# Attention inside a fused 8-core network: the order of the steps in query blocks 1 and 2

## The chip, the cores and the metric

One Trainium2 chip. The program runs on all 8 cores, each with its own data. The metric is the device time in microseconds of the slowest core, so a change counts only as far as it shortens the core that ends last.

## The reference, cut to what matters

Four layers; layers 0 and 2 begin with attention, layers 1 and 3 with a convolution module, and each ends with an MLP. The change lies in the attention of layers 0 and 2. A latent token sits on a grid of 16 rows by 64 columns. A query row attends to 8 key rows (a clamped window), to 16 columns of each, with a bias that depends on the offset, and beside that to 256 cached context tokens:

```python
s_loc = jnp.einsum('brjqhd,brjkhd->bhrjqk', qg, kb) * scale + bias[None]
s_ctx = jnp.einsum('brjqhd,blhd->bhrjql', qg, k_ctx) * scale
p = jax.nn.softmax(jnp.concatenate([s_loc, s_ctx], axis=-1), axis=-1)
o = einsum(p[..., :n_loc], vb) + einsum(p[..., n_loc:], v_ctx)
```

The softmax is a sum over all its keys, so the keys may be taken in any order.

## The kernel before

The program is written out by hand. A planner, `make_plan`, appends jobs to one list for each engine, in the order in which that engine works through them; the semaphores say only who waits for whom. Nothing reorders a list afterwards.

Attention works on eight pairs of heads, `hp` 0 to 7. Keys are taken in chunks of 128 (two grid rows), queries in blocks of 256 (four grid rows, `blk` 0 to 3), and two more blocks (4 and 5) hold prompt tokens. `unit_steps(blk)` says how a block is cut into steps. A step fills two PSUM banks, one for each head of the pair, with up to 512 score columns. Block 1 needs chunk 0 for two query rows, chunks 1, 2 and 3 for all four, chunk 4 for three and chunk 5 for one; block 2 is its mirror. So each of them has four steps: `ctx` (the cached context), and three `own` steps, which hold two chunks, three chunks and a single chunk. The first two of these are 512 columns wide, the single chunk 128.

Each step passes through four engines' jobs:

- `scores` (TensorE, L1150) into PSUM banks `2*(k%2)` and the next one. It waits until the step two before has left these banks.
- `biased` (VectorE, L1514), one instruction for each chunk of an own step: adds the bias table and moves the scores to one of two buffers `zb`. The last of them frees the banks. It waits for the exponential of the own step two before, which empties its `zb`.
- `probs` (ScalarE): the exponential, from `zb` (L1339), or straight from PSUM for a `ctx` step (L1345) or a prompt step (L1348), where it frees the banks itself.
- `values` (TensorE, L1178 and L1181): weighted values and the sum of weights.

After a block's last step ScalarE forms the reciprocal of the sum (`sums`, L1356 and L1361) and VectorE multiplies (`finish`, L1522).

There are 16 steps for each pair of heads: block 0 has steps 0 to 2, block 1 steps 3 to 6, block 2 steps 7 to 10, block 3 steps 11 to 13, and blocks 4 and 5 one each. (For the last pair the prompt blocks come first.) The loop at L679 takes two steps at a time. I call one turn a pass and name it by its odd `s`: pass 3 issues the scores of steps 4 and 5, then the values of steps 1 and 2; pass 5 the scores of 6 and 7 and the values of 3 and 4; pass 7 the scores of 8 and 9 and the values of 5 and 6; and so on. At the end of a pass TensorE gets a stretch of projections for later head pairs (`stream`, L1115), which asks for nothing from this softmax: 18 matrix instructions in a pass for `hp` 0 to 3, 12 for `hp` 4 and 5, 10 or 12 for `hp` 6, some 22 (output projections) for `hp` 7. VectorE empties each finished projection from PSUM (L1499, L1433; L1484 for an output projection), queued behind the pass's `biased` and `finish`.

On ScalarE the two exponentials of a pass are queued by `ready = sorted(...)`, L699: a `ctx` step's goes ahead of an own step's.

Of the kernel before, what the change touches and what calls it, by code (L numbers as in the profile page):

```python
# [101 lines left out]
def chunk_rows(c):  # L102
    out = []
    for rq in range(16):
        rs = row_start(rq)
        if rs <= 2 * c + 1 and rs + 7 >= 2 * c:
            out.append(rq)
    return out
# [168 lines left out]
def unit_steps(blk):  # L277

    if blk >= 4:
        return [("pair", [(kc, kc * 256) for kc in range(2)], 512)]  # L280
    out = [("ctx", [(lc, lc * 256) for lc in range(2)], 512)]
    rows = {c: [r for r in chunk_rows(c) if blk * 4 <= r < blk * 4 + 4] for c in range(8)}
    for chunks in (((0, 1), (2, 3)), ((1, 2), (3, 4, 5), (0,)), ((5, 6 - 2), (3, 6, 7), (2,)), ((4, 5), (6, 7)))[blk]:
        o, ent = 0, []
        for c in chunks:
            ent.append((c, rows[c][0], len(rows[c]), o))
            o += 64 * len(rows[c])
        assert o <= 512
        out.append(("own", ent, o))
    assert sorted(e[0] for st in out[1:] for e in st[1]) == [c for c in range(8) if rows[c]]  # L290
    return out


def make_plan():
    p = Plan()
    at = p.at
# [205 lines left out]
    def attention(l, arriving=None, room=None):  # L502
        i = l // 2
# [46 lines left out]
        def oprod(fch, t, lo=0, hi=8, ctx=None):  # L550
            def evac(b):
                residual("o", l, fch // 4, fch % 4, t, fch, 16, b, ctx, 4)
                if ctx is None:
                    stored = [at["kv_store", p.n["stage"] - 1 - m] for m in range(4)]
                    p.add("act", "squares", "sq_early", (l, fch), at["resid", "o", l, 0, fch, t], stored)
                    at["sq", l, 1, fch, t] = at["sq_early", l, fch]
                    if 0 < fch < 7:
                        p.add("pool", "presum_pool", "presum", (l, 1, fch, t), None, None, None)
            return group("oprod", (l, fch, t), pieces["o", fch // 4], at["att_out", i, 7, 4 * t // 2 + 1], lo, hi, evac)
# [38 lines left out]
        def ada_now():  # L598
            if ("ada", 0) in pieces and pieces["adas"]:
                n, la, ja = pieces["adas"].pop(0)  # L600
                b, freed = p.bank(6, 8)
                p.add("pe", "products", "ada", (la, ja), n, b, freed)
                p.drop_piece(n)
                if p.place[n] == 5 and len(pieces["adas"]) > 2:
                    p.load_piece(5, ("products", p.count["products"]))
                p.freed[b] = p.add("dve", "mods", "mods", (la, ja), b)
                if ja in (3, 9):
                    p.add("dve", "mods", "coef", (la, ja // 6))
        pieces["adas"] = [pieces["ada", m] for m in range(6)] if l == 0 else []

        steps = []
        for hp in range(8):
            for blk in (0, 1, 2, 3, 4, 5) if hp < 7 else (4, 5, 0, 1, 2, 3):
                kinds = unit_steps(blk)
                for m, (kind, ent, width) in enumerate(kinds):
                    steps.append({"hp": hp, "blk": blk, "kind": kind, "ent": ent, "width": width,
                                  "first": m == 0, "last": m == len(kinds) - 1})
# [6 lines left out]
        def scores(k):  # L624
            st = steps[k]
            b = 2 * (k % 2)
            p.add("pe", "products", "scores", (i, k), st, b, (p.freed[b], p.freed[b + 1]))
            if st["kind"] == "own":
                st["z"] = p.turn("z")
                for e in range(len(st["ent"])):  # L630
                    p.freed[b] = p.add("dve", "biased", "biased", (i, k, e), st, b, st["z"])

        def probs(k):
            st = steps[k]
            b = 2 * (k % 2)
            if st["kind"] == "own":
                p.add("act", "probs", "probs", (i, k), st, b, st["z"])
                p.n["z_slot", st["z"]] = ("probs", i, k)
            else:
                p.freed[b] = p.add("act", "probs", "probs", (i, k), st, b, None)  # L640
            p.freed[b + 1] = p.freed[b]

        def values(k):
            st = steps[k]
            p.add("pe", "products", "pv", (i, k), st, p.freed[st["bank"]] if st["first"] else None)

        def sums(k):
            st = steps[k]
            key = (i, st["hp"], st["blk"])
            if ("recip_at", st["bank"]) in p.n:  # L650
                p.n[("recip_before",) + key] = p.n["recip_at", st["bank"]]
            p.n["recip_at", st["bank"]] = ("att_out",) + key
            p.add("act", "recip", "sumln", key, k, st)
            p.add("act", "recip", "recip", (i, st["hp"], st["blk"]), st)

        def finish(k):
            st = steps[k]
            p.freed[st["bank"]] = p.add("dve", "att_out", "att_out", (i, st["hp"], st["blk"]), st)

        def stream_of(hp):  # L660
            out = []
            if hp < 6:
                if hp == 0:
                    out += [proj(1, 1, 1, 6, 8), proj(0, 1, 1, 6, 8), proj(0, 1, 2, 6, 8), proj(1, 1, 2, 6, 8)]
                else:
                    out += [proj(1, hp + 1, 1, 6, 8), proj(0, hp + 1, 1, 6, 8), proj(0, hp + 1, 2, 6, 8),
                            proj(1, hp + 1, 2, 6, 8)]
                out += [vprod(1, blk, 6, 8) for blk in range(3 * hp, 3 * hp + 3)] if hp < 4 else []
                out += [proj(0, hp + 2, 0, 6, 8), proj(1, hp + 2, 0, 6, 8)]
            elif hp == 6:  # L670
                out += [proj(0, 7, 2, 6, 8), proj(1, 7, 2, 6, 8), proj(1, 7, 1, 6, 8), proj(0, 7, 1, 6, 8)]
            return out
# [6 lines left out]
        for k in range(1, 128, 2):  # L679
            hp, s = divmod(k, 16)  # L680
            if s == 1:
                assert not stream
                stream = stream_of(hp)
                done, begin, total = 0, 0, 8 * len(stream)
                span = 16 if hp < 6 else 12
                pos = 0
            if (hp, s) in ((1, 3), (1, 11), (3, 3), (4, 3), (5, 3), (6, 3)):
                ada_now()
            if hp == 7 and s == 5:
                stream = [oprod(fch, 2, 6, 8) for fch in range(8)]  # L690
                begin, span, total, done = 4, 12, 64, 0
            if k < 127:
                scores(k + 1)
                scores(k + 2)
            for n in (k - 2, k - 1):
                if n >= 0:
                    values(n)
            ended = [n for n in (k - 2, k - 1) if n >= 0 and steps[n]["last"]]
            ready = sorted((n for n in (k + 1, k + 2) if n < 128), key=lambda n: steps[n]["kind"] == "own")  # L699
            for n in ready[:1]:  # L700
                probs(n)
            for n in ended:
                sums(n)
            for n in ready[1:]:
                probs(n)
            for n in ended:
                finish(n)
            if stream:
                want = min(total, -(-total * (s - begin + 1) // span))
                while done < want:  # L710
                    mm = min(want - done, 8 - pos)
                    stream[0](pos, pos + mm)
                    pos += mm
                    done += mm
                    if pos == 8:
                        stream.pop(0)
                        pos = 0
            if s == 15:
                if hp + 2 < 8:
                    p.add("pool", f"ld_tab{hp % 2}", "tab", (i, hp + 2), at["biased", i, k - 2, 1], by=16)  # L720
                if hp == 3:
                    p.drop_piece(pieces["v", 1])
                if hp % 2 == 0:
                    p.drop_piece(pieces["qk", hp // 2])
# [199 lines left out]
    for l in range(DEPTH):  # L924
        if l % 2 == 0:
            attention(l, ctx0 if l == 0 else None, room)
        else:
            conv(l)
        mlp(l, (2, 0, 1) if l % 2 == 0 else (0, 1, 2))
# [961 lines left out]
```

## Time and profile before

| | |
|---|---|
| time before, median of 3 runs | 2391.0 us (2389.86 to 2394.23) |
| the profiled execution, its own time | 2396.57 us |
| its span on the slowest core (core 0) | 2395.0 us |
| spans of the 8 cores | 2383.9 to 2395.0 us |
| TensorE matmul busy, of the span | 2282.3 us, 95% |
| VectorE busy | 1502.9 us, 63% |
| ScalarE busy | 1310.4 us, 55% |
| step loop of layer 0 | from about 101 to 330 us |
| step loop of layer 2 | from about 1265 to 1482 us |

Busy is the time in which an engine has an instruction in flight. A share of the whole span says little about a stage: what a stage waits for is read from its own stretch.

### The profile page before, as it was taken

The page shows a single profiled execution, that of the slowest core. Times are in us where ns is not written, and L with a number is a line of the kernel's source. Part 1 is how long each engine was busy: PE and PEld are TensorE (multiplying, and loading weights), DVE is VectorE, ACT ScalarE, POOL GpSimd, SP SyncE. Part 2 cuts the span into 40 slices and gives each one's busy share as a digit, 9 for nine tenths or more (in the row PEclk, how much of TensorE's full clock was granted, in tenths as well). Part 3 has the DMA queues.
Part 4 walks back from the last instruction along what each step waited for, and adds up shares of the span by engine and source line. Part 5 has one row for each costly group of instructions (what it writes and reads, how often), then busy time and mean ns, then how long its engine had stood idle before and what let it go on. Part 6 is the DMA issues. An engine that isn't in the chain of part 4 may idle for free.

```text
span 2395.0 us, 43618 instructions; the slowest of 8 cores (2383.9 to 2395.0 us)
## 1 busy us (share of the span) xinstructions
PE 2282.3 (95%) x15708; PEld 1107.5 (46%) x15708; DVE 1502.9 (63%) x2080; ACT 1310.4 (55%) x2086; POOL 318.9 (13%) x451
## 2 busy tenths in 40 slices
PE   3899899999999999999999998999999999999997
PEld 1355544444445534444445554444444454444443
DVE  1567667778456688779356776787855657632335
ACT  3456777657253577558245677764735346620324
POOL 1211131000002041100011112200000113100000
PEclk9899999999999999999999999999999999999999
DMA  9865518666224207686234451466632330322322
GB/s 198 181 137 132 111 24 159 111 116 108 45 44 83 57 11 121 112 150 106 53 84 111 106 106 28 81 111 109 115 62 41 78 67 19 62 46 52 53 53 106
DMA packets 74219, 212.56 MB, mean 89 GB/s; under 512 B 7436, under 2 KB 13708, under 8 KB 73880
## 3 DMA queue, kind: packets, MB, share of 16 engines
q0 software_dynamic: 49168, 169.30, 40.3%
q1 hardware_dynamic: 24840, 40.46, 5.0%
q8 instruction: 130, 2.13, 0.4%
q14 instruction: 81, 0.66, 0.1%
HBM read 332.73 MB, written 31.48 MB: 152 GB/s over the span
## 4 chain that ended last, share of the span: by engine, by line
PE 85%; DVE 5%; issue 3%; ACT 3%; DMA 3%; POOL 1%; SPq 0%; ACTq 0%; DVEq 0%; another core or an unknown queue 0%; POOLq 0%
PE ps L1066 63%; PE ps L1115 11%; PE ps L1199 3%; PE ps L1150 2%; DVE scr L1514 2%; PE ps L1178 2%; DMA ring<-wall 2%; PE ps L1181 2%; PE ps L1089 1%; DVE big L1609 1%; DMA scr<-big 1%; DVE xTs L1484 0%; SPq L1791 0%; ACT scr L1348 0%; ACT scr L1356 0%
## 5 line engine op out<-in xcount | busy, mean ns | idle before, releaser
L1066 PE MATMUL ps<-hTs,ring 128*128 128x512 bf16 x4160 | 908.7, 380 | 7.3 <-ACT hTs L1419 7.3
L1066 PE MATMUL ps<-big,ring 128*128 128x512 bf16 x3072 | 667.0, 379 | 0.0
L1066 PEld LDWEIGHTS ps<-hTs,ring 128*128 128x128 bf16 x4160 | 407.0, 98 | 499.2 <-issue 14.7
L1066 PEld LDWEIGHTS ps<-big,ring 128*128 128x128 bf16 x3072 | 300.5, 98 | 362.3
L1484 DVE SCALAR_TENSOR_TENSOR xTs<-ps,mod,xTs 128x512 f32<-128x512 f32 x288 | 212.9, 748 | 265.3 <-PE ps L1066 250.8
L1490 DVE TENSOR_TENSOR big<-big 128x512 bf16<-128x512 f32 x384 | 263.2, 692 | 171.0 <-ACT big L1329 165.6
L1329 ACT ACTIVATE big<-ps 128x512 f32<-128x512 f32 x384 | 224.4, 590 | 257.8 <-PE ps L1066 216.5
L1284 ACT ACTIVATE scr<-xTs 128x512 bf16<-128x512 f32 x184 | 112.3, 624 | 245.3 <-DVE xTs L1484 216.7
L1514 DVE SCALAR_TENSOR_TENSOR scr<-ps,vecs_s,scr 128x512 f32<-128x512 f32 (+1 forms) x320 | 194.8, 664 | 37.6 <-PE ps L1150 37.0
L1339 ACT ACTIVATE scr<-scr 128x1024 bf16<-128x1024 f32 (+1 forms) x160 | 147.1, 919 | 114.6 <-DVE scr L1514 114.6
L1115 PE MATMUL ps<-hTs,ring 128*64 128x512 bf16 (+1 forms) x1408 | 192.7, 390 | 10.3 <-DMA ring<-wall 5.5
L1274 ACT ACTIVATE ada_first<-ada_first 128x1024 f32<-128x1024 f32 x144 | 152.0, 1056 | 88.7 <-DVE ada_first L1458 70.3
L1274 ACT ACTIVATE big<-big 128x1024 f32<-128x1024 f32 x144 | 152.0, 1056 | 76.5 <-DVE big L1458 73.5
L1458 DVE TENSOR_TENSOR ada_first<-big,scond_r 128x1024 f32<-128x1024 bf16 x144 | 175.4, 1218 | 17.6 <-DMA big<-wada 17.5
L1633 POOL DMA_DIRECT2D ring<-wall x97 | 69.6, 718 | 836.5 <-PE ps L1066 638.6
L1458 DVE TENSOR_TENSOR big<-big,scond_r 128x1024 f32<-128x1024 bf16 x144 | 175.4, 1218 | 0.0
L1475 DVE TENSOR_TENSOR scr<-xTs,ps 128x512 f32<-128x512 f32 x216 | 138.7, 682 | 45.5 <-ACT ps L1305 43.5
L1320 ACT ACTIVATE hTs<-scr,mod,coef 128x512 bf16<-128x512 f32 x192 | 142.0, 804 | 42.0 <-DVE scr L1475 41.9
L1115 PEld LDWEIGHTS ps<-hTs,ring 128*64 128x64 bf16 (+1 forms) x1408 | 88.0, 111 | 80.3 <-issue 24.2
L1178 PE MATMUL ps<-scr,big 128*64 128x256 bf16 (+3 forms) x1024 | 116.9, 272 | 5.7 <-issue 3.2
L1181 PE MATMUL ps<-scr,onesb 128*64 128x256 bf16 (+3 forms) x1024 | 112.1, 266 | 0.0
L1150 PE MATMUL ps<-big 64*128 64x256 bf16 (+3 forms) x1024 | 82.5, 265 | 29.6 <-DVE scr L1514 17.2
(106 smaller groups left out, 1911.3 us busy)
## 6 DMA issues: line engine op xcount, KB each, us to landing
ring<-wall POOLq DMA_DIRECT2D x97, 1024.0 KB, 10.3
big<-wada POOLq DMA_DIRECT2D x72, 512.0 KB, 6.5
kTo<-big SPq DMA_DIRECT2D x48, 256.0 KB, 3.9
vo<-big SPq DMA_DIRECT2D x48, 256.0 KB, 2.5
scr<-tabs POOLq DMA_DIRECT2D x16, 736.0 KB, 8.1
big<-wall POOLq DMA_DIRECT2D x7, 1024.0 KB, 20.8
yT<-scr SPq DMA_DIRECT2D x24, 256.0 KB, 2.1
xTs<-xT POOLq DMA_DIRECT2D x2, 2048.0 KB, 52.5
```

The source lines that it names most:

```text
L1066: ins = e.matmul(ps[b], lhsT=wv[:, kc, fc * fw:(fc + 1) * fw], rhs=src[:, kc, t * 512:(t + 1) * 512], start=(kc == 0), stop=(kc == nk - 1))
L1115: ins = e.matmul(ps[b][side * cols:(side + 1) * cols, :], lhsT=lhs[:, o + side * cols:o + (side + 1) * cols], rhs=rhs, start=(kc == 0), st ...
L1178: e.matmul(ps[b][64 * par:64 * par + 64, c0:c0 + n], lhsT=src[:, c, h * 64:(h + 1) * 64], rhs=pt[:, par, o:o + n], start=first, stop=True, ...
L1181: ins = e.matmul(ps[b][64 * par:64 * par + 64, 256 + c0:256 + c0 + n], lhsT=ones_b[:, 0:64], rhs=pt[:, par, o:o + n], start=False, stop=Tr ...
L1274: e.activation(out=ada_p[r % 2], in_=ada_p[r % 2], func=AF.Copy, accum_out=ada_acc[:, j % 2, 2 * (h % 2) + c, s_:s_ + 1]).then_inc(sems["a ...
L1320: e.activation(out=hT[:, c, t * 512:(t + 1) * 512], in_=ntmp[m % 3][:, :], func=AF.Identity, scale=coefs[l % 2][:, k, c, s_:s_ + 1], bias= ...
L1329: e.activation(out=relu_t[u % 3][:, :], in_=ps[b], func=AF.Relu).then_inc(sems["relu"], 1)
L1339: e.activation(out=pT[k % 4][:, :, 0:n], in_=zb[z % 2][:, :, 0:n], func=AF.Exp).then_inc(sems["probs"], 1)
L1458: e.tensor_tensor(out=ada_p[r % 2], in0=ada_w[h % 2][:, c, :], in1=scond_r[:, s_, :], op=ALU.mult).then_inc(sems["ada_mul"], 1)
L1484: e.scalar_tensor_tensor(out=out, in0=in0, scalar=mods[l % 2][:, g0 + fch, s_:s_ + 1], in1=out, op0=ALU.mult, op1=ALU.add).then_inc(sems[" ...
L1490: e.tensor_tensor(out=hid[:, (j % 4) * 4 + fc, t * 512:(t + 1) * 512], in0=relu_t[u % 3][:, :], in1=relu_t[u % 3][:, :], op=ALU.mult).then ...
L1514: e.scalar_tensor_tensor(out=zb[z % 2][:, :, o:o + n], in0=two[:, :, o:o + n], scalar=V("gate", 1, c * 4 + blk), in1=tab[hp % 2][:, :, o0: ...
```

## The change

The single-chunk step of blocks 1 and 2 now comes first among their own steps and the full two-chunk step last; the three-chunk step keeps its place. The second hunk replaces a fixed place (`k - 2`, entry 1) by "the last own step among the latest five", since block lists may end differently; for every `hp` at which it is used (0 to 5) that is step 13 with its second entry, as before.

```diff
-    for chunks in (((0, 1), (2, 3)), ((1, 2), (3, 4, 5), (0,)), ((5, 6 - 2), (3, 6, 7), (2,)), ((4, 5), (6, 7)))[blk]:
+    for chunks in (((0, 1), (2, 3)), ((0,), (3, 4, 5), (1, 2)), ((2,), (3, 6, 7), (5, 4)), ((4, 5), (6, 7)))[blk]:
...
-                    p.add("pool", f"ld_tab{hp % 2}", "tab", (i, hp + 2), at["biased", i, k - 2, 1], by=16)
+                    n = max(n for n in range(k - 4, k + 1) if steps[n]["kind"] == "own")
+                    last_biased = at["biased", i, n, len(steps[n]["ent"]) - 1]
+                    p.add("pool", f"ld_tab{hp % 2}", "tab", (i, hp + 2), last_biased, by=16)
```

On VectorE, in `hp` 4 of layer 0, from pass 3 to pass 11 the list was this (L1514 is `biased`, one chunk for each instruction; `x3` are three in a row; L1522 is `finish`; L1499 and L1433 empty projections):

```order
L1514 SCALAR_TENSOR_TENSOR scr<-ps,vecs_s,scr 128x2x256 x3
L1514 SCALAR_TENSOR_TENSOR scr<-ps,vecs_s,scr 128x2x192
L1514 SCALAR_TENSOR_TENSOR scr<-ps,vecs_s,scr 128x2x64
L1522 TENSOR_TENSOR big<-ps,scr 128x256
L1499 COPY big<-ps 128x512
L1514 SCALAR_TENSOR_TENSOR scr<-ps,vecs_s,scr 128x2x128
L1433 TENSOR_SCALAR big<-ps 128x512
L1514 SCALAR_TENSOR_TENSOR scr<-ps,vecs_s,scr 128x2x256 x3
```

and is now this, at the same place (all lines of the file below the second hunk are two higher, so L1516 is `biased`, L1524 `finish`):

```order
L1516 SCALAR_TENSOR_TENSOR scr<-ps,vecs_s,scr 128x2x128
L1516 SCALAR_TENSOR_TENSOR scr<-ps,vecs_s,scr 128x2x256
L1516 SCALAR_TENSOR_TENSOR scr<-ps,vecs_s,scr 128x2x192
L1516 SCALAR_TENSOR_TENSOR scr<-ps,vecs_s,scr 128x2x64
L1524 TENSOR_TENSOR big<-ps,scr 128x256
L1501 COPY big<-ps 128x512
L1516 SCALAR_TENSOR_TENSOR scr<-ps,vecs_s,scr 128x2x256 x2
L1435 TENSOR_SCALAR big<-ps 128x512
L1516 SCALAR_TENSOR_TENSOR scr<-ps,vecs_s,scr 128x2x128
```

Pass 3 had five `biased` and pass 5 one; now they have four (one of them small) and two. `finish` and the emptying of projections keep their places between them.

On TensorE, in pass 5 of the same head pair, the rows from the scores to the stream were (L1150 `scores`, L1178 and L1181 `values`, L1115 the stream; rows of the same two forms that repeat are left out):

```order
L1150 MATMUL ps<-big 128x128 x2
L1150 MATMUL ps<-big 128x256 x4
...
L1178 MATMUL ps<-scr,big 64x256 x2
L1181 MATMUL ps<-scr,onesb 64x256 x2
L1115 MATMUL ps<-hTs,ring 64x512 x12
```

and now are

```order
L1152 MATMUL ps<-big 128x256 x8
L1180 MATMUL ps<-scr,big 64x256 x2
L1183 MATMUL ps<-scr,onesb 64x256 x2
...
L1180 MATMUL ps<-scr,big 64x128 x2
L1183 MATMUL ps<-scr,onesb 64x128 x2
L1117 MATMUL ps<-hTs,ring 64x512 x12
```

The scores of the full step have moved from pass 3 into pass 5, and the small step's values from pass 7 into pass 5. On ScalarE, `hp` 4, passes 3 and 5, the list before was

```order
L1339 ACTIVATE scr<-scr 128x1024 x2
L1356 ACTIVATE scr<-ps 128x256
L1361 ACTIVATE scr<-scr 128x256
L1339 ACTIVATE scr<-scr 128x1024
L1345 ACTIVATE scr<-ps,vecs_s 128x1024
L1339 ACTIVATE scr<-scr 128x2x128
```

(the first of the two in its first row still belongs to pass 1), and now is

```order
L1341 ACTIVATE scr<-scr 128x1024
L1341 ACTIVATE scr<-scr 128x2x128
L1358 ACTIVATE scr<-ps 128x256
L1363 ACTIVATE scr<-scr 128x256
L1341 ACTIVATE scr<-scr 128x1024
L1347 ACTIVATE scr<-ps,vecs_s 128x1024
L1341 ACTIVATE scr<-scr 128x1024
```

The small exponential stands first in pass 3, and a full one stands behind the context's in pass 5. The lists of GpSimd and of the DMA queues are unchanged.

## Rows read from the trace of the kernel before

**Rows 1.** Waits of TensorE, 100 to 340 us (layer 0): us in total, times, longest.

```profile
PE ps L1150 <- DVE scr L1514: 9.7, 15, 1.3
PE ps L1150 <- ACT scr L1348: 4.5, 5, 2.1
```

**Rows 2.** The same view, layer 2 (from 1250 us): in total, times, longest.

```profile
PE ps L1150 <- DVE scr L1514: 7.5, 16, 1.2
```

**Rows 3.** Timeline of TensorE, layer 0, hp 4: start, length, instruction; scores only.

```profile
228.41 0.61 PE L1150 MATMUL ps<-big 64*128 64x256 bf16 x10
...
231.24 0.23 PE L1150 MATMUL ps<-big 64*128 64x128 bf16 x2
231.97 0.40 PE L1150 MATMUL ps<-big 64*128 64x256 bf16 x4 [0.51 <-DVE scr L1514]
...
234.59 0.61 PE L1150 MATMUL ps<-big 64*128 64x256 bf16 x10
...
237.11 0.23 PE L1150 MATMUL ps<-big 64*128 64x128 bf16 x2
...
240.78 0.61 PE L1150 MATMUL ps<-big 64*128 64x256 bf16 x8
...
244.22 0.40 PE L1150 MATMUL ps<-big 64*128 64x256 bf16 x4 [0.54 <-DVE scr L1514]
```

**Rows 4.** Timeline of VectorE, the same head pair: end of pass 1 to pass 5.

```profile
226.02 1.40 DVE L1514 SCALAR_TENSOR_TENSOR scr<-ps,vecs_s,scr 128x512 f32<-128x512 f32 x2
...
228.98 2.85 DVE L1514 SCALAR_TENSOR_TENSOR scr<-ps,vecs_s,scr 128x512 f32<-128x512 f32 x5 [0.23 <-PE ps L1150]
232.42 0.42 DVE L1522 TENSOR_TENSOR big<-ps,scr 128x256 bf16<-128x256 f32 x1 [0.59 <-ACT scr L1361]
232.76 0.68 DVE L1499 COPY big<-ps 128x512 f32<-128x512 f32 x1
233.36 0.47 DVE L1514 SCALAR_TENSOR_TENSOR scr<-ps,vecs_s,scr 128x256 f32<-128x256 f32 x1
```

**Rows 5.** Timeline of ScalarE, the same head pair, passes 3 and 5.

```profile
230.48 1.06 ACT L1339 ACTIVATE scr<-scr 128x1024 bf16<-128x1024 f32 x1 [1.68 <-DVE scr L1514]
231.44 0.36 ACT L1356 ACTIVATE scr<-ps 128x256 f32<-128x256 f32 x1
...
233.17 1.10 ACT L1345 ACTIVATE scr<-ps,vecs_s 128x1024 bf16<-128x1024 f32 x1
234.17 0.40 ACT L1339 ACTIVATE scr<-scr 128x256 bf16<-128x256 f32 x1
```

**Rows 6.** Timeline of TensorE, layer 0, hp 2 (18-instruction stream): scores.

```profile
171.29 0.61 PE L1150 MATMUL ps<-big 64*128 64x256 bf16 x10
...
174.77 0.63 PE L1150 MATMUL ps<-big 64*128 64x128 bf16 x6
...
185.11 0.61 PE L1150 MATMUL ps<-big 64*128 64x256 bf16 x8
```

**Rows 7.** Timeline of TensorE, layer 0, hp 6: scores of passes 3 and 11.

```profile
279.82 0.61 PE L1150 MATMUL ps<-big 64*128 64x256 bf16 x10
...
292.18 0.61 PE L1150 MATMUL ps<-big 64*128 64x256 bf16 x8
```

**Rows 8.** Timeline of TensorE, layer 0, hp 7 (22-instruction stream).

```profile
309.51 0.30 PE L1178 MATMUL ps<-scr,big 128*64 128x256 bf16 x2 [0.71 <-ACT scr L1339]
...
319.64 0.58 PE L1150 MATMUL ps<-big 64*128 64x128 bf16 x6
...
324.01 0.61 PE L1150 MATMUL ps<-big 64*128 64x256 bf16 x8
```

**Rows 9.** Timeline of TensorE, layer 2, hp 4: passes 3 to 11.

```profile
1381.60 0.63 PE L1150 MATMUL ps<-big 64*128 64x256 bf16 x10
1382.97 0.30 PE L1178 MATMUL ps<-scr,big 128*64 128x256 bf16 x2 [0.19 <-ACT scr L1339]
...
1394.12 0.61 PE L1150 MATMUL ps<-big 64*128 64x256 bf16 x8
```

## The prediction

> **What bounds the kernel now.** The page gives TensorE 95% of the span, so outside its gaps nothing can be gained by reordering. I therefore read the waits of TensorE first, for the two stretches of attention alone. The largest is the same in both layers: the scores (L1150) wait for VectorE's `biased` (L1514), 9.7 us in 15 places in layer 0 and 7.5 us in 16 places in layer 2 [rows 1, 2]. The second, for ScalarE's exponentials of prompt steps (L1348), is 4.5 us in layer 0 [rows 1]; it lies in passes 15 and in the prompt blocks of the last head pair, which the change does not touch.
>
> Then the timeline of TensorE over one head pair, hp 4 of layer 0. I read the start of each pass's scores and take differences. Pass 3 starts at 228.41 and pass 5 at 231.24: 2.83 us, with no wait in it. Pass 5 lasts to 234.59, 3.35 us; in it the scores of step 7 could only start at 231.97, behind VectorE. Pass 7 lasts 2.52 us to 237.11, and pass 9 3.67 us to 240.78 [rows 3]. Both long passes are the ones that follow a pair of steps with five `biased`.
>
> The timeline of VectorE shows why. In pass 3 its five `biased` run from 228.98 for 2.85 us, to 231.83, and the scores of step 7 start 0.14 us later [rows 3, 4]. In pass 5 there is a single small one of 0.47 us [rows 4]. VectorE is not full over the head pair; its work for the scores comes in lumps of five and one, and TensorE waits for the lump of five because its own work in a pass (2.83 us) is shorter than start delay plus 2.85 us. Of a lump of four that ends in block 3 it waits too (0.54 us at 244.22) [rows 3].
>
> **What an unhindered pass costs.** A full pass takes 2.83 us with a stream of 12 matrix instructions [rows 3] and 3.48 us with 18 (171.29 to 174.77) [rows 6], so an instruction of the stream is worth 0.65/6 = 0.108 us. A pass whose values hold the small step takes 2.52 us, 0.31 less [rows 3]. The small step's scores have half as many matrix instructions as its values, so a pass with its scores should be about 0.15 shorter: 2.68 us (12) or 3.33 us (18). This 0.15 is an estimate from the 0.31. So pass 5 of hp 4 lost 3.35 - 2.68 = 0.67 us and pass 9 lost 3.67 - 2.68 = 0.99 us.
>
> The bracketed idle time says only 0.51 for the wait in pass 5 [rows 3]. The Trainium skill (Perfetto Trace Analysis, section "Tensor Engine Instruction (MATMUL, LD_WEIGHTS)") says that the end of a matmul in a profile is an estimate worked out from its size. Taken at the bracket, pass 5 would be worth a quarter less than by its start times, and the whole sum below about 12 us. The start times are what I go by, since they need no modelled end.
>
> **The change, part by part.** Nothing is added or removed: the same instructions of the same sizes, on all engines, so the price of every single one stays. What moves is this. The full step's scores, `biased` (two, 1.40 us [rows 4]) and exponential go from the first to the second of the two passes, and the small step's (0.47 us [rows 4], exponential 0.40 us [rows 5]) the other way. I work hp 4 through, with time 0 at the start of pass 3.
>
> Pass 3: the small `biased` starts at about 0.4 and the three-chunk ones follow. Five took 2.85; without the first two (1.40 less an overlap of 0.08) the three-chunk step is 1.5, and with the small one ahead 1.9. They end at 2.3 instead of 3.4. Pass 3 itself is 2.68 long. Step 7's scores, due at about 2.9, find their banks free: the wait of 0.67 is gone.
> Pass 5: VectorE has first the `finish` (0.42) and a projection (0.68) [rows 4], which follow the reciprocal and end at about 3.6; then the two full `biased` to 5.0. Pass 5 is 2.52 long (it has the small values now) and ends at 5.2, so step 8's scores wait for nothing. ScalarE does the context's exponential (1.10) [rows 5] from 3.5 to 4.6 and the full own step's (1.06) [rows 5] from 5.1 to 6.15.
> Pass 7: the values of step 6 are reached at 5.2 + 0.9 = 6.1 and can start at 6.25. This is a new wait, about 0.15 to 0.2 us. `biased` of step 9 also waits for this exponential, as it needs its buffer, and ends at 7.8; step 11's scores are due at 8.2.
> Pass 9 is like pass 5, with no wait, and a second new wait of about 0.1 comes in pass 11. There VectorE's lump of four for block 3 sets the pace anyway, counted from the start of pass 11, so that one costs nothing, nor do the 0.31 us by which pass 11 becomes longer.
>
> Passes 3 to 9 of hp 4: now 12.37 us (228.41 to 240.78) [rows 3]; afterwards 2.68 + 2.52 + 2.68 + 2.52 = 10.40, with 0.2 of new wait 10.6. Gain 1.75 us. The other head pairs by the same reading:
>
> - hp 0 to 3, 18 instructions: passes 3 to 9 of hp 2 take 13.82 us (171.29 to 185.11) [rows 6]; unhindered 3.33 + 3.17 + 3.33 + 3.17 = 13.0, and 0.31 comes back in pass 11, where nothing absorbs it here. Gain 0.5 each, 2.0 in a layer. The new wait has 0.65 us more room here, so 0.
> - hp 5 is taken as hp 4: 1.75.
> - hp 6, 10 to 12 instructions: 12.36 us now [rows 7]; afterwards 2.46 + 2.30 + 2.68 + 2.30 = 9.74, and 0.6 for new waits (step 8's scores come 0.4 before VectorE is done at 5.15, and 0.2 for values). Gain 2.0.
> - hp 7, 22 instructions: here the pass from 319.64 to 324.01 takes 4.37 us [rows 8] against 3.33 + 4 x 0.108 = 3.76: VectorE reaches the output projection late, behind the five. Gain 0.6.
> - Layer 0: 2.0 + 1.75 + 1.75 + 2.0 + 0.6 = 8.1 us.
> - Layer 2: hp 4 takes 12.52 us for the same passes [rows 9], with a wait of step 2's values that stays (0.2); gain 1.7. The rest as in layer 0: 8.0 us.
>
> Sum: 16.1 us. After the step loops comes work in which TensorE waits for no other engine, so an earlier start there is an earlier end. The second hunk names the same event as before: 0.
>
> The profiled execution took 2396.57 us, so its counterpart would take 2380.5. It lies 5.6 above the median of the runs, 2391.0; the gain counts from there: 2374.9, rounded **2375**.
>
> **The unknown: a full own step's exponential behind the context's.** The trace has this place only once per head pair (steps 2 and 3). There it costs 0.19 us in layer 2 with a stream of 12 [rows 9], and nothing at that place with 18. The dearest wait of values for an exponential is 0.71 [rows 8]. I take 0.2, as the place is the same kind. It counts in 12 places (two passes, hp 4 to 6, two layers). At 0 the gain would be 19 us, at 0.7 about 9.
>
> **Rivals.**
> *The wait moves and nothing is gained.* What TensorE saves at the banks it waits for the exponential instead, by 1.2 us or more in each of the 12 places: within 0.2% of 2391. Against it: the exponential would have to end at 7.3 in my schedule, not 6.15, with ScalarE idle before it. 0.06.
> *Half is given back.* The new waits are near 0.7, or the hp 0 to 3 share does not come: 6 to 9 us, about 2384. For it: projections may reach VectorE just ahead of the two full `biased`. 0.08.
> *Slower, by the score buffer.* The three-chunk `biased` of pass 7 waits for the exponential of the full step, which now stands behind the context's; VectorE keeps its order, so all its later work stands too, projections as well. Before, a small exponential (0.40) stood there, ending 1.0 after the context's start. This turns the sign if that exponential ends over 1.6 us later than I have it, so that each of 28 places costs over 0.6; at 0.8 it would be 2398. Nothing near it is in the rows. 0.03.
> *The change does nothing to the slowest core.* All cores run one program, and a difference between cores (11 us in this execution) comes from elsewhere. Counted in the first rival.
> The forecast, 10 to 20 us gained: 0.83.
>
> **How the numbers follow.** The forecast's cases cover 2371 to 2381. The range must leave out no more than 2 in 10: 2370 to 2384 takes in the half-gain case in part. A measurement of this kernel tells about 0.2% (4.8 us) from no change. Faster by more than that: 0.83 + 0.07 = 0.90; the same 0.07; slower 0.03.
>
> **What would show it.** In the trace after: the waits of scores for `biased` fall from 9.7 to about 4 us in layer 0, since those at block 3 and in the last head pair's blocks stay; in hp 4 of layer 0 the bracket at step 7's and step 11's scores is gone, and passes 3 to 9 take about 10.6 us; a small new wait of L1180 for L1341 appears in pass 7. The wait for the prompt exponentials stays near 4.5. The prediction is wrong if pass 7 takes over 3.3 us in hp 4, or if passes 5 and 9 are as long as before.

## The result, and the profile after

| | |
|---|---|
| time after, median of 21 runs | 2375.4 us |
| time before, median of 21 runs on the same chip | 2393.8 us |
| ratio, 95% interval | 0.9934 [0.992, 0.9947] |
| in us | -15.8 [-12.7, -19.1] |
| predicted | 2375 us (2370 to 2384), 16.1 us gained |

Some runs of either kernel take 2 to 18% longer, with the cores of a die at a lower granted clock; the medians here are of all runs, while ratios and intervals leave those runs out, so the gain is 15.8 us and not the 18.4 us between the medians.

I read the profile after in the same order as that before. First the page of core 7, its head and its busy line: the 8 cores take 2363.9 to 2374.3 us, and the busy times of the three engines are within 0.7% of those before. The number of instructions, 43618, is the same. Of the 20.7 us by which this core's span is shorter than that of core 0 before, 13.1 are idle time of TensorE; the other 7.6 are in its busy time, which rests on modelled ends.

```profile
span 2374.3 us, 43618 instructions; the slowest of 8 cores (2363.9 to 2374.3 us)
PE 2274.7 (96%) x15708; PEld 1107.8 (47%) x15708; DVE 1506.4 (63%) x2080; ACT 1319.3 (56%) x2086; POOL 318.3 (13%) x451
```

Then the waits of TensorE after, core 7, 100 to 340 us (layer 0): us in total, times, longest.

```profile
PE ps L1152 <- ACT scr L1350: 4.5, 5, 2.1
PE ps L1152 <- DVE scr L1516: 3.1, 7, 1.1
PE ps L1117 <- issue: 2.2, 1, 2.2
```

And 1240 to 1480 us (layer 2), same core:

```profile
PE ps L1180 <- ACT scr L1341: 1.6, 4, 0.8
PE ps L1152 <- DVE scr L1516: 1.3, 6, 0.3
```

The wait of scores for `biased` fell from 9.7 to 3.1 us in layer 0 and from 7.5 to 1.3 in layer 2 [rows 1, 2]; the one for prompt exponentials stayed at 4.5. Over the eight cores the wait for `biased` was 8.2 to 11.7 us in layer 0 (95 to 345 us) and is now 1.4 to 4.3. Cores differ mostly in the first wait of the step loop: 1.14 us of the 3.1 here, at 102.59.

Timeline of TensorE after, core 7, hp 4 of layer 0: the scores that open passes 3, 5, 7, 9 and 11, and both pairs of pass 13, to be laid beside [rows 3].

```profile
223.58 0.45 PE L1152 MATMUL ps<-big 64*128 64x128 bf16 x8
...
226.25 0.61 PE L1152 MATMUL ps<-big 64*128 64x256 bf16 x8
...
228.76 0.45 PE L1152 MATMUL ps<-big 64*128 64x128 bf16 x8
...
231.67 0.61 PE L1152 MATMUL ps<-big 64*128 64x256 bf16 x8
...
234.17 0.61 PE L1152 MATMUL ps<-big 64*128 64x256 bf16 x8
...
237.07 0.39 PE L1152 MATMUL ps<-big 64*128 64x256 bf16 x4
237.62 0.40 PE L1152 MATMUL ps<-big 64*128 64x256 bf16 x4 [0.15 <-DVE scr L1516]
```

Eight instructions now run as one group in every pass of blocks 1 and 2, where two and four stood apart with a bracket between them. By start times the passes take 2.67, 2.51, 2.91 and 2.50 us, together 10.59 instead of 12.37 [rows 3].

VectorE of the same stretch, beside [rows 4]:

```profile
223.99 1.93 DVE L1516 SCALAR_TENSOR_TENSOR scr<-ps,vecs_s,scr 128x256 f32<-128x256 f32 x4
226.18 0.42 DVE L1524 TENSOR_TENSOR big<-ps,scr 128x256 bf16<-128x256 f32 x1 [0.26 <-ACT scr L1363]
226.52 0.68 DVE L1501 COPY big<-ps 128x512 f32<-128x512 f32 x1
227.12 1.40 DVE L1516 SCALAR_TENSOR_TENSOR scr<-ps,vecs_s,scr 128x512 f32<-128x512 f32 x2
```

One lump of 2.85 us has become 1.93 and 1.40. But look at `finish` (L1524) too: before it started 4.0 us after pass 3 began (232.42 less 228.41) [rows 3, 4], now 2.6 us. The prediction hardly speaks of that; the experiments show that the gain needs it too.

### The profile page after: what moved, and what is told of

The parts are those of the page before. It is cut to its first block, busy times and chain, and to the rows that moved or that the text cites. A ratio compares the mean times of both kernels' runs of the same rounds, so it can differ in the third digit from the quotient of the medians.

```text
span 2374.3 us, 43618 instructions; the slowest of 8 cores (2363.9 to 2374.3 us)
## 1 busy us (share of the span) xinstructions
PE 2274.7 (96%) x15708; PEld 1107.8 (47%) x15708; DVE 1506.4 (63%) x2080; ACT 1319.3 (56%) x2086; POOL 318.3 (13%) x451
## 3 DMA queue, kind: packets, MB, share of 16 engines
q8 instruction: 130, 2.13, 0.4%
## 4 chain that ended last, share of the span: by engine, by line
PE 88%; issue 3%; DVE 3%; DMA 3%; ACT 3%; POOL 1%; SPq 0%; another core or an unknown queue 0%; DVEq 0%; ACTq 0%; POOLq 0%
PE ps L1068 64%; PE ps L1117 13%; PE ps L1180 3%; PE ps L1201 2%; PE ps L1152 2%; PE ps L1183 2%; DMA ring<-wall 2%; PE ps L1091 1%; DVE big L1611 1%; DMA scr<-big 1%; DVE scr L1516 0%; ACT scr L1341 0%; SPq L1793 0%; ACT scr L1350 0%; DVE xTs L1486 0%
## 5 line engine op out<-in xcount | busy, mean ns | idle before, releaser
L1516 DVE SCALAR_TENSOR_TENSOR scr<-ps,vecs_s,scr 128x512 f32<-128x512 f32 (+2 forms) x320 | 195.9, 664 | 37.8 <-PE ps L1152 34.9
L1347 ACT ACTIVATE scr<-ps,vecs_s 128x1024 bf16<-128x1024 f32 x64 | 71.2, 1113 | 70.0 <-PE ps L1152 43.5
```

Of the source, the lines that this page charges most:

```text
L1516: e.scalar_tensor_tensor(out=zb[z % 2][:, :, o:o + n], in0=two[:, :, o:o + n], scalar=V("gate", 1, c * 4 + blk), in1=tab[hp % 2][:, :, o0: ...
```

## The experiments

Each was timed against the kernel before on the same chip; line numbers can be shifted by two or more. "hp 4" always means passes 3 to 9 of hp 4 in layer 0, by start times: 12.37 us before, 10.59 after.

**1 and 2. Which part of the order matters?** Both edits are to the tuples of blocks 1 and 2: in the first only the wide steps change places, in the second the small step goes to the middle.

```diff
-((1, 2), (3, 4, 5), (0,)), ((5, 6 - 2), (3, 6, 7), (2,))
+((3, 4, 5), (1, 2), (0,)), ((3, 6, 7), (5, 4), (2,))     # first
+((1, 2), (0,), (3, 4, 5)), ((5, 4), (2,), (3, 6, 7))     # second
```

> The changed kernel, but in blocks 1 and 2 the three-chunk step comes first, the two-chunk step second and the single-chunk step last: only the two large steps are exchanged against the kernel before. Theory (the lump: what counts is how many biased instructions stand between the scores of two passes): passes 3 and 7 still have five biased, so passes 5 and 9 of head pair 4 in layer 0 stay near 3.35 and 3.67 us and the time stays within 0.1% of before. Rival (what helps is that the two-chunk step no longer comes first, or that the bank of the second step is freed in another order): 4 us or more of the 16 come with this exchange.

Measured: 1.0002 [0.9993, 1.0011]; hp 4 has the waits of before. The order of the wide steps counts for nothing, within 0.1%; a pair with both of them lumps five `biased`, whichever is first.

> The changed kernel, but with the single-chunk step in the middle: two chunks, one, three. Theory (lump): passes 3 and 7 now have three biased (about 1.8 us) and passes 5 and 9 three (about 1.5 us), as even as in the changed kernel, so the gain is the same, ratio to before 0.993 to 0.994, with passes 3 to 9 of head pair 4 in layer 0 at 10.4 to 10.8 us. Rival (the single-chunk step must come first, since its exponential and its bank are then out of the way for the sums of the block before; or the full two-chunk step must come last): half the gain or less.

Measured: **1.0027 [1.0017, 1.0037], slower**, though five and one had become three and three. That the lump alone makes the wait, which is how my prediction argued, falls here. TensorE, core 5, hp 4 of that kernel (the scores of passes 3, 5, 7, 9 and 11, and one wait of values):

```profile
227.67 0.45 PE L1152 MATMUL ps<-big 64*128 64x256 bf16 x6
...
230.34 0.61 PE L1152 MATMUL ps<-big 64*128 64x256 bf16 x10
...
234.30 0.45 PE L1152 MATMUL ps<-big 64*128 64x256 bf16 x6 [0.82 <-DVE scr L1516]
...
235.45 0.30 PE L1180 MATMUL ps<-scr,big 128*64 128x256 bf16 x2 [0.47 <-ACT scr L1341]
...
237.31 0.61 PE L1152 MATMUL ps<-big 64*128 64x256 bf16 x10
...
240.92 0.61 PE L1152 MATMUL ps<-big 64*128 64x256 bf16 x8 [0.71 <-DVE scr L1516]
```

ScalarE of the same stretch:

```profile
229.75 1.06 ACT L1341 ACTIVATE scr<-scr 128x1024 bf16<-128x1024 f32 x1 [1.68 <-DVE scr L1516]
230.71 0.37 ACT L1358 ACTIVATE scr<-ps 128x256 f32<-128x256 f32 x1
231.17 0.42 ACT L1363 ACTIVATE scr<-scr 128x256 f32<-128x256 f32 x1
```

and VectorE:

```profile
228.25 1.80 DVE L1516 SCALAR_TENSOR_TENSOR scr<-ps,vecs_s,scr 128x512 f32<-128x512 f32 x3 [0.23 <-PE ps L1152]
231.69 0.42 DVE L1524 TENSOR_TENSOR big<-ps,scr 128x256 bf16<-128x256 f32 x1 [1.64 <-ACT scr L1363]
232.03 0.68 DVE L1501 COPY big<-ps 128x512 f32<-128x512 f32 x1
232.63 1.53 DVE L1516 SCALAR_TENSOR_TENSOR scr<-ps,vecs_s,scr 128x512 f32<-128x512 f32 x3
```

Read from the bottom: the next three `biased` start only at 232.63, although their scores, begun at 230.34, are shown as done by 230.95. In front of them stands `finish`, for which VectorE idles 1.64 us. It waits for the reciprocal, and that stands on ScalarE behind a full exponential, which itself had to wait for `biased`. `finish` starts 4.0 us after pass 3 began (231.69 less 227.67), as in the kernel before; there only one small `biased` stood behind it, here three do. ScalarE was idle for 1.68 us before that exponential. The sums began at 230.71; with nothing ahead of them, as in experiment 6 below, they begin 1.6 us after the pass does, which would be 229.27 here. The Trainium skill (Perfetto Trace Analysis, section "Tensor Engine Instruction (MATMUL, LD_WEIGHTS)") notes that these two engines work strictly in order, and the trace agrees: nothing passed the waiting `finish`. In the changed kernel the exponential ahead of the sums is the small one (0.42 us), and it is ready early.

**3 and 4. One block at a time.** New order in block 1 alone, then in block 2 alone.

```diff
+((0,), (3, 4, 5), (1, 2)), ((5, 4), (3, 6, 7), (2,))     # block 1 alone
+((1, 2), (3, 4, 5), (0,)), ((2,), (3, 6, 7), (5, 4))     # block 2 alone
```

> New order in block 1 alone. Worked through as in the prediction: pass 5's wait goes, pass 7 gets 0.3 us longer (full values) and by that much the wait of pass 9 for its five biased shrinks. Head pair 4 of layer 0: passes 3 to 9 take 11.4 us (12.4 before, 10.6 with both). Head pairs 0 to 3 gain 0.5 each. Over both layers about 10.8 us, ratio 0.9955. Rival (the two blocks' gains simply add, each by the wait that it removes): 0.67 of 1.66 in head pair 4, so 6 us, ratio 0.9975.

Measured: 0.9958 [0.9945, 0.9972], hp 4 11.37 us.

> New order in block 2 alone. By the hand schedule head pair 4 of layer 0 takes 11.1 to 11.2 us for passes 3 to 9, head pairs 0 to 3 gain 0.35 each, both layers about 11 us, ratio 0.9953. With the block 1 alone run that sums to 22 us against 16 for both: each alone also feeds on the other's wait. Rival (gains add): 10 us here and 6 there.

Measured: 0.9941 [0.9928, 0.9955], hp 4 11.05 us. Either block alone removes its own wait, but together they save less (15.8 us) than the sum (10.1 + 14.1 us). In hp 4 it is 1.78 against 1.00 + 1.32 us, and most of that can be read: the change in block 1 alone also shortens the wait in block 2, to 0.44 us from 0.82 before, so that part is counted twice. TensorE, core 7, block 1 alone, passes 9 and 11:

```profile
231.18 0.23 PE L1152 MATMUL ps<-big 64*128 64x128 bf16 x2
231.85 0.40 PE L1152 MATMUL ps<-big 64*128 64x256 bf16 x4 [0.44 <-DVE scr L1516]
...
234.47 0.61 PE L1152 MATMUL ps<-big 64*128 64x256 bf16 x8
```

How the rest of the 8.4 us divides between such overlaps and the uncertainty of three ratios is not settled.

**5 and 6. The sums ahead of the exponentials.** These complete a table of two by two: lump even or not, sums early or late. In passes 3 and 7 `sums` is queued before the first own exponential; with the old tuples (5) and with those of experiment 2 (6).

```diff
+            early = s in (3, 7)
+            if early:
+                for n in ended:
+                    sums(n)
...
-            for n in ended:
-                sums(n)
+            if not early:
+                for n in ended:
+                    sums(n)
```

> The kernel before (old step order), but in passes 3 and 7 ScalarE does the sums of the block that has ended (and so the reciprocal) ahead of both exponentials of the pass, and no longer between them. This is the cell 'five biased in a lump, sums early'. Theory (two conditions: the lump of five itself is what TensorE waits for in the old order; late sums hurt only once the lump is gone): the banks of step 5 come free no earlier, so no change, within 0.15% of before, pass 5 of head pair 4 in layer 0 stays at 3.35 us. Rival (it was the sums, which stood behind a full exponential in the old order, that cost the time, and the lump nothing): most of the 16 us come from this edit alone, ratio near 0.994.

> The single-chunk step in the middle (as in e2, which took 0.27% longer than before), with the sums ahead of both exponentials in passes 3 and 7. The cell 'even lumps, sums early'. Theory (with the full step first its exponential of 1.06 us stands ahead of the sums; VectorE's multiplication by the reciprocal then comes late and holds up, in VectorE's list, the projection and the next biased behind it): passes 3 to 9 of head pair 4 in layer 0 fall from 13.25 us in e2 to 10.6 to 10.9, ratio to before 0.9935 to 0.995. Rival (it is the place of the three-chunk step, or the small step's bank, that spoils e2): no change against e2, ratio about 1.0025.

| ratio | sums behind a full exponential | sums early |
|---|---|---|
| five and one `biased` | 1 (before) | 1.0002 [0.9992, 1.0011] |
| three and three | 1.0027 [1.0017, 1.0037] | 0.996 [0.9947, 0.9972] |

Neither alone gains; both together do, but experiment 6 fell short of what I expected of it on both counts: 0.996 against 0.9935 to 0.995, and 11.07 us for hp 4 against 10.6 to 10.9. It saves 9.6 us, the change 15.8. The 0.48 us in hp 4 can be placed. The small values of block 2 lie in pass 11, outside the stretch (0.31), and pass 7, which holds small scores and small values, takes 2.73 us (230.56 to 233.29) where 2.37 would be due by the prediction's prices: 0.36 of wait, against 0.23 in pass 7 of the changed kernel. What the rest of the 6 us consists of was not traced further.

In experiment 6, core 4, hp 4 takes 11.07 us instead of the 13.25 of experiment 2, and VectorE's stall ahead of `finish` is 0.22 us instead of 1.64:

```profile
225.63 1.80 DVE L1521 SCALAR_TENSOR_TENSOR scr<-ps,vecs_s,scr 128x512 f32<-128x512 f32 x3 [0.23 <-PE ps L1157]
227.65 0.43 DVE L1529 TENSOR_TENSOR big<-ps,scr 128x256 bf16<-128x256 f32 x1 [0.22 <-ACT scr L1368]
227.99 0.68 DVE L1506 COPY big<-ps 128x512 f32<-128x512 f32 x1
228.60 1.53 DVE L1521 SCALAR_TENSOR_TENSOR scr<-ps,vecs_s,scr 128x512 f32<-128x512 f32 x3
```

The changed kernel reaches both conditions with one table: no lump of five (four and two), and only a small exponential in front of the sums. That these two are all that it does is not shown, as experiment 6 meets both and gains less.

**7. Where the gain sits.** The new order for hp 4 to 7 only (`unit_steps(blk, hp >= 4)`).

> The new order for head pairs 4 to 7 alone, the old one for 0 to 3. By the sum of the prediction head pairs 0 to 3 bring 0.5 us each in each layer, 4 of 16 in all; so this one should gain 12 us, ratio 0.995. Rival (the wide stream of 18 hides the waits altogether, and the start times misled): all 16 us, ratio 0.9935.

Measured: 0.9945 [0.993, 0.996], 13 us. So most of the gain is in these four head pairs, and a few us are left for hp 0 to 3, as in the sum; the intervals are too wide to size that rest.

**8 to 12. Beyond the change.** Experiment 9 is the changed kernel again, next to 10 to 12 on one chip. Experiment 8 takes the prompt exponentials, the largest wait now left, one pass apart:

```diff
+        for hp in range(7):
+            n = 16 * hp + 13
+            steps[n], steps[n + 1] = steps[n + 1], steps[n]
```

Experiment 10 empties, in passes 3 and 7 of hp 4 to 6, the projection one pass later, behind the next `biased`, to give pass 7 its 0.2 us back. Experiment 11 is 8 with hp 6's projections spread over all eight passes where six had them (`span = 16`); 12 is all three.

```diff
-                    evac(state["b"])
+                    if hold[0]:
+                        p.freed.stamp(state["b"])
+                        held_back.append(lambda: evac(state["b"]))
+                    else:
+                        evac(state["b"])
...
+            while held_back:
+                held_back.pop(0)()
...
+            hold[0] = 4 <= hp < 7 and s in (3, 7)
```

> The changed kernel, and beside it, for head pairs 0 to 6, the last step of block 3 and the first prompt block exchanged: passes 11 and 13 then hold one own and one prompt step each (two biased and two biased) where they held two own (four biased) and two prompt steps. The lump theory carried to block 3: the waits left there (0.15 to 0.23 us at the second scores of pass 13) and the one for a prompt exponential in pass 15 (0.38 us in head pairs 4 and 5, 1.08 in 6) go, 2 to 5 us less than the changed kernel in all, ratio to before 0.9915 to 0.993. Rival (the order of two exponentials of about 1 us each with the sums between them now delays the sums as in e2): no gain over the changed kernel, or a loss.

> The changed kernel again, as the measure for the three runs beside it. All theories: ratio to before 0.9925 to 0.9945.

> The changed kernel, but for head pairs 4 to 6 a projection that ends in pass 3 or 7 is emptied by VectorE behind the biased of the next pass and no longer ahead of them. Theory (the new wait of 0.2 us in pass 7 comes from VectorE, which starts the two full biased 0.3 us late, behind a projection; ScalarE is not the limit): the full step's exponential ends 0.3 us earlier, pass 7 of head pair 4 falls from 2.91 to 2.68 to 2.75 us; 1 to 2 us less than the changed kernel in all, which the timing may just not resolve. Rival (the exponential is late because the context's stands ahead of it in ScalarE): pass 7 stays at 2.9 us.

> The interleaved kernel of e8, and beside it head pair 6 spreads its projections over all eight passes (8 matrix instructions each) where it used six (10 or 12). Theory (TensorE's waits in passes 13 and 15 of head pair 6, 0.9 and 0.3 us in e8, come from having no stream to cover VectorE and ScalarE there): they shrink, passes 3 to 11 lose less than that, 1 to 2 us less than e8, 3 to 4 less than the changed kernel, ratio 0.992. Rival (the stream is only moved, and what is won at the end of head pair 6 is lost in its passes 3 to 9): the same as e8.

> All three together: the interleaved block 3, the stretched stream and the projection behind the biased. Theory: the gains add, 4 to 6 us less than the changed kernel, ratio to before 0.991 to 0.992. Rival (each works on the same short passes, as block 1 and block 2 did): no more than the better of e10 and e11.

| | ratio to before | median of all runs, us |
|---|---|---|
| 8, prompt steps apart | 0.9921 [0.9908, 0.9935] | 2374.9 |
| 9, changed kernel again | 0.9927 [0.9915, 0.9939] | 2378.5 |
| 10, projection behind | 0.994 [0.9927, 0.9953] | 2381.9 |
| 11, 8 and hp 6 spread | 0.9914 [0.9899, 0.9928] | 2376.1 |
| 12, all three | 0.9931 [0.9918, 0.9943] | 2379.9 |

Experiment 8 halves the prompt wait of layer 0 (4.5 to 2.4 us) and opens small ones elsewhere; its ratio, 0.9921, does not tell it from the changed kernel's (0.9927 and 0.9934). Waits of TensorE, core 5, 100 to 340 us:

```profile
PE ps L1155 <- DVE scr L1519: 4.1, 5, 1.9
PE ps L1120 <- issue: 2.5, 1, 2.5
PE ps L1155 <- ACT scr L1353: 2.4, 2, 2.1
...
PE ps L1183 <- DVE big L1527: 1.0, 3, 0.4
```

Experiment 10 did what it was made for: pass 7 fell from 2.91 to 2.68 us. But the projection's own PSUM bank now comes free late, and the stream of pass 5 stops for it. TensorE, core 7, passes 5 and 7:

```profile
225.17 0.61 PE L1161 MATMUL ps<-big 64*128 64x256 bf16 x8
...
227.90 0.62 PE L1126 MATMUL ps<-hTs,ring 128*64 128x512 bf16 x4 [0.58 <-DVE big L1510]
228.45 0.45 PE L1161 MATMUL ps<-big 64*128 64x128 bf16 x8
...
231.13 0.61 PE L1161 MATMUL ps<-big 64*128 64x256 bf16 x8
```

Pass 5 takes 3.28 us instead of 2.51, hp 4 11.14 instead of 10.59. So the 0.2 us is cheaper than this way to remove it: 14.4 us under the kernel before where the changed kernel is 17.5 under it, though the intervals overlap. Experiment 11 has the lowest ratio of all, some 3 us under the changed kernel on the same chip; as the intervals overlap, it is not shown to be better. It beats the kernel before by 20.6 us. In experiment 12 the three edits do not add: 0.9931 where 0.991 to 0.992 was expected, no better than 11 alone.

## Why the prediction was right, and where it was not

- **The bound.** Right: the waits of scores for `biased` were the place. The page's busy shares moved by a point at most.
- **The absolute time: in part luck.** 2375 came from 2374.9, which is 2391.0 less 16.1. The 2391.0 was the median of three runs; over 21 it is 2393.8. Only the gain is a test of the argument.
- **The sum: errors that cancel.** From the first scores of a head pair to those of the next, start times agree within 0.03 us on all cores for hp 2 to 6 of layer 0, and within 0.15 for hp 1 to 6 of layer 2. In layer 0, hp 5 gained more than the 1.75 taken over from hp 4: its passes 3 to 9 went from 12.72 to 10.59 us. In layer 2, hp 5 and 6 gained far less than the terms copied from layer 0. The pairs of 18 instructions gained more than 0.5. For these eleven pairs the terms sum to 13.45 us, the measured gains to 13.66.

| gain, us: predicted, measured | layer 0 | layer 2 |
|---|---|---|
| hp 1 | not compared | 0.5, 0.71 |
| hp 2 | 0.5, 0.71 | 0.5, 0.91 |
| hp 3 | 0.5, 0.55 | 0.5, 0.71 |
| hp 4 | 1.75, 1.78 | 1.7, 1.37 |
| hp 5 | 1.75, 2.13 | 1.75, 1.37 |
| hp 6 | 2.0, 1.98 | 2.0, 1.44 |

- **hp 4 of layer 0.** 10.6 predicted, 10.59 measured on cores 0 and 7. The new wait in pass 7 is there and of the size taken: the pass takes 2.91 us against 2.68 unhindered. It has no bracket of its own, since the step's values follow others whose shown length covers the gap; only start times show it:

```profile
229.55 0.20 PE L1180 MATMUL ps<-scr,big 128*64 128x64 bf16 x2
229.58 0.20 PE L1183 MATMUL ps<-scr,onesb 128*64 128x64 bf16 x2
229.81 0.30 PE L1180 MATMUL ps<-scr,big 128*64 128x256 bf16 x2
```

  The first two groups, of 64 columns, start 0.03 us apart; the next starts 0.23 us later. In the kernel before the same place took 0.03 (235.57 to 235.60, core 0).
- **hp 0 to 3: the term was too small.** Passes 3 to 9 of hp 2 are right: 13.0 predicted, 12.96 measured (167.74 to 180.70). But only 0.15 of that comes back before the next pair, not 0.31, so hp 2 gained 0.71 and not 0.5.
- **hp 6.** 10.3 predicted, 10.37 measured (271.09 to 281.46).
- **hp 7: the term was mis-sized, 0.6 for 0.78 us.** The pass that I set at 3.76 us has the small step's values in it now, so 3.17 + 4 x 0.108 = 3.60 was due; it takes 3.58 (309.75 to 313.33). Its neighbours change by the 0.15 of small scores against small values and nearly cancel: 11.50 us for the three before (312.51 to 324.01), 10.72 after (302.61 to 313.33).
- **Layer 2, hp 4: the term was too large, 1.7 for 1.36 us.** Pass 3 took 3.23 us before and takes 3.24 after. The scores in it are shorter by 0.15, but the values behind them wait for the exponential of step 2, which comes no earlier, so the saving there is idle time. And I priced that wait by its bracket, 0.19: by start times the pass was 3.23 against 2.83 unhindered, 0.40, and that is what stayed. This is the reading that I had turned down for pass 5. From pass 3 to pass 11, TensorE after, core 7:

```profile
1367.65 0.63 PE L1152 MATMUL ps<-big 64*128 64x128 bf16 x8
...
1369.04 0.30 PE L1180 MATMUL ps<-scr,big 128*64 128x256 bf16 x2 [0.19 <-ACT scr L1341]
...
1370.89 0.61 PE L1152 MATMUL ps<-big 64*128 64x256 bf16 x8
...
1378.81 0.61 PE L1152 MATMUL ps<-big 64*128 64x256 bf16 x8
```

- **What would show it: one sign missed.** I said that about 4 us of the wait for `biased` would stay in layer 0. 1.4 to 4.3 us stayed, 3.1 on core 7. The stall at block 3 fell from 0.54 us [rows 3] to 0.15, because the pass ahead of it now has no small values: pass 11 takes 2.90 us (234.17 to 237.07) where it took 2.51 (240.78 to 243.29), and VectorE gets its lump of four done behind work that was needed anyway. The sum was right to let those 0.31 us of pass 11 cost nothing; this sign should have said that the stall shrinks by as much.
- **The explanation was incomplete.** "Its work for the scores comes in lumps of five and one" is true and not enough: three and three was slower than before. My schedule for hp 4 had `finish` behind the reciprocal and done in time, so its number came out right; the sentence that a reader would carry away did not. That the sums are no longer behind a full exponential belongs beside it.
- **Bracket or start times.** The whole time hardly decides between them: by the brackets the sum was to be below about 12 us, and 15.8 [12.7, 19.1] was measured. The two views of waits alone fell by 6.6 and 6.2 us. A pass does decide: one with the small step's scores and no wait was priced at 2.68 us by start times, and pass 3 now takes 2.67, so pass 5 before (3.35) did lose 0.67 us and not the bracketed 0.51. The Trainium skill (Perfetto Trace Analysis, section "Tensor Engine Instruction (MATMUL, LD_WEIGHTS)") has the end of a matmul as an estimate; the runs agree with going by starts.
- **The unknown.** The pass that stood for it, pass 7 of hp 4, lost 0.23 us against the 0.2 taken. Two figures beside it were off: the dearest wait of values for an exponential was 0.77 us (layer 2, 1461.54), not 0.71, and with 12 places the two ends come to 18.5 and 10 us rather than 19 and 9.
- **The rivals.** The wait did not move (hp 4 in experiment 9: 10.59 again), nothing near half was given back, and on core 7 VectorE waited for an exponential that held a score buffer `zb` only once in each layer, 0.5 and 0.2 us. The kind of loss that the last rival feared is real, though: in experiment 2 an in-order VectorE stood behind one late result and the sign turned. The late result was the reciprocal, not `zb`.

## What to carry to other kernels

When two engines feed each other through short queues, work out for each pass when every queue's *blocking* instruction can start, not only how much work the pass has: an evenly spread engine that idles behind one late small instruction can be worse than a lumpy one (1.0027 against 1 here). Put the shortest, earliest-ready producer in front of what a downstream in-order queue waits for. And price a stall by differences of start times against an unhindered pass of the same make-up, counting which half-size parts are in it; the bracket of pass 5 was a quarter short here. Do so for every layer: the terms copied from layer 0 to layer 2 were the ones most off.

## What the runs showed of the hardware

- A row's length on VectorE includes an end that the next instruction overlaps: a single 128x2x256 `biased` is shown with 0.74 us, two in a row take 1.40, so the second starts 0.66 us after the first. Rates go by start to start.

```profile
221.85 0.74 DVE L1516 SCALAR_TENSOR_TENSOR scr<-ps,vecs_s,scr 128x512 f32<-128x512 f32 x1
```

- On most of the slowest cores TensorE stops once in layer 0 with nothing that the profile shows ("issue"): 3.2 us before, 2.2 after, 1.9 and 1.6 in experiments 1 and 2, none in experiments 4, 5 and 10. It is there with the old order and the new, and the places differ; its cause was not found.
- The same kernel gained 15.8 us in one series and 17.5 in another; an edit worth 3 us, as experiment 11 over the changed kernel, stays below what such a series can tell.
